# Two x loads of the third block moved ahead of a gain row's load in SyncE's queue

## The chip, the cores and the metric
The kernel runs on all 8 cores of one Trainium2 chip. Each core computes one element of the batch, with the same program and its own x and mem; there is no traffic between cores. The time is the device time of the slowest core in microseconds (us).

## What is computed
One layer of an encoder trunk, per batch element: x is 2048 tokens by 1024, mem is 256 by 1024, all float32.

```
h = rmsnorm(x, g_mix_pre);  proj = h @ w_in            # fq, fk, fv, gate, cq, ck, cv
y = [rmsnorm(forgetting_attention), rmsnorm(chunked_attention)]
x = x + rmsnorm(y @ w_out, g_mix_post)                 # site "mix"
h = rmsnorm(x, g_mem_pre);  y = cross_attention(h, mem_n) @ w_mo
x = x + rmsnorm(y, g_mem_post)                         # site "mem"
h = rmsnorm(x, g_ff_pre);   y = square(relu(h @ w_ff1)) @ w_ff2
x = x + rmsnorm(y, g_ff_post)                          # site "ff"
```

Both attentions of the first step have 8 heads of 64; the cross-attention has 4 heads of 256; the MLP's hidden width is 4096.

## The kernel before
The 2048 tokens go through in four blocks I = 0 to 3 of 512 tokens, each in four tiles t of 128 tokens. The work is a list of units that `schedule` (L265) makes and `weave` (L234) puts in an order written out by hand in `ORDER` (L38). Each engine's program walks the same list and does its share of each unit, so the list sets the order of work on TensorE (PE), ScalarE (ACT) and VectorE (DVE). Semaphores join the engines: each wait is written where the operand is used. GpSimd (POOL) only issues the weight loads, and SyncE (SP) the loads of x, mem and the gain rows and the stores.

The units that matter here, in the order of the list around the edit:

- `kw`, `vw` fold weights of the cross-attention in the first block. Their results lie in four slabs (1 MB each) and are also stored to HBM by `store_folded` (L1572) for the later blocks.
- `sc` (PE L879, ACT L1064): scores of the cross-attention of block 0, tile t, half h. ("sc", 0, 3, 0) is the last reader of the slab ("q", 0, 0). PE's products out of that slab are named `bank<-arena,actT`.
- `op` (PE L860, ACT L1043, DVE L1392): an output projection; DVE multiplies by the gain row held in `gbc`, which `row_loaded` (L664) waits for. `gbc` (128 x 1024 float32, in three parts) holds the row of one site at a time; SP loads the next row when DVE has read the former.
- `sa`: a score product of the attention on PE, then the exponential on ACT (L1027). `sb`: the product with the values (PE L845).
- `xa`, `xb`, `tr` with "mix": the first norm of an x tile of a later block. `xa` squares and sums the tile on ACT (L968, then two small ones L970 and L972), `xb` scales it on DVE (L1240), `tr` transposes it on PE (L724) and DVE evacuates (L1264). The x tiles of the third block (J = 2) are handled while block 0 is in its MLP.
- `f1`: one of 32 column groups of the MLP's first product: 8 matmuls 128x512 on PE, the relu on ACT (L1086), the square on DVE (L1444).

In the list the relevant stretch reads: four `sa` of the second block (the last attention head pair), ("xa", "mix", 2, 0), the transposes of block 0 for its MLP, eight `sb`, four `sa`, ("f1", 0, 0), ("xa", "mix", 2, 1), ("f1", 0, 1) to ("f1", 0, 3), ("tr", "mix", 2, 0), four `sb`, ("f1", 0, 4) and so on; ("xa", "mix", 2, 2) stands behind ("f1", 0, 4) and ("xa", "mix", 2, 3) behind ("f1", 0, 13). ("f1", 0, 2) writes the PSUM bank that the first of these latter four `sa` used, so it waits for that one's exponential on ACT.

The x tiles pass through two staging buffers, `xstage` (L598), each 128 x 1024 float32. Together they are the memory of the slab that the list of slabs adds behind the first five (the "sixth slab", `arena[:, 24:32, :]`). Tiles 0 and 1 of block 2 can be loaded once the last owner of that slab, ("q", 0, 0), has been read (semaphore `pe_sc`) and its store has landed (`fold0`); `load_xs` (L1551) waits for both. Tiles 2 and 3 reuse the same buffers, each once `xb` of tile 0 or 1 has read it (`dv_xn`).

SP's program is one sequence. For block 0 it runs: `store_folded` (the last of its stores waits for `vw`), three loads of the g_mem_post row (each waits until DVE has used the g_mix_post row for tile 3), three loads of the g_ff_post row (each waits until DVE has used the g_mem_post row for tile 3: `dv_pg` of ("op", 0, "mem", 3, 0) and (…, 1)), then the four `load_xs(2, t)`.

Of the kernel before, what the change touches and what calls it, by code (L numbers as in the profile page):

```python
# [85 lines left out]
def attn_items(I, kind):  # L86
    if kind == "fox":
        return [(e, j) for j in range(4 * I + 4) for e in range(2)]
    return [(e, j) for j in range(max(0, 4 * I - 4), 4 * I + 4) for e in range(2)]
# [206 lines left out]
def folded_of(u):  # L296

    return ("q" if u[0] == "kw" else "mo", 0, u[1])
# [195 lines left out]
def build():  # L494
# [182 lines left out]
    def xr(I, t):  # L677
        return (xres_last if I == NSB - 1 else xres)[:, t, :]

    def xs_buf(J, t):  # L680
        return xres[:, t, :] if J == 0 else xsecond[t] if J == 1 and t >= 2 else xstage[t % 2]

    def xs_ready(J, t):
        if J == 0:
            return d[f"xf{t}"], 16
        if J == 1 and t >= 2:
            return d[f"xt{t}"], 16
        return d[f"xs{t % 2}"], 16 * (1 if J == 1 else 2 * J - 2 + t // 2)

    def slab_buf(key):  # L690
        return wsl[slab_at[key][0]]

    def slab_sem(key):
        b, uses = slab_at[key]
        return d[f"w{b}"], 16 * uses
# [478 lines left out]
    def spilled(key):  # L1174
        return d[f"fold{DIRECT.index(key)}"], 16
# [372 lines left out]
    def sp_program(eng):  # L1548
        sp = Once(eng)

        def load_xs(J, t):  # L1551
            if J == 2 and t < 2:
                sp.wait_ge(s["dv_xn"], n["dv_xn", ("mix", 1, t)])
                before = T["last_of"].get(EX)
                if before is not None:
                    end = T["slab_end"][before]
                    sp.wait_ge(s[end[0]], n[end])
                    if before in DIRECT:
                        sp.wait_ge(*spilled(before))
            elif J >= 2:  # L1560
                sp.wait_ge(s["dv_xn"], n["dv_xn", ("mix", J - 1, t + 2) if t < 2 else ("mix", J, t - 2)])
            rows = slice((4 * J + t) * 128, (4 * J + t + 1) * 128)
            eng.dma_start(out=xs_buf(J, t), in_=x_d[rows, :]).then_inc(xs_ready(J, t)[0], 16)

        def load_xr(I, t):
            eng.dma_start(out=xr(I, t), in_=x_d[(4 * I + t) * 128:(4 * I + t + 1) * 128, :]).then_inc(d[f"xr{t}"], 16)

        def load_gbc(dram, part):
            c0, c1 = GBC_PARTS[part]
            eng.dma_start(out=gbc[:, c0:c1], in_=dram[:, c0:c1]).then_inc(d[f"gbc{part}"], 16)  # L1570

        def store_folded():  # L1572
            for key in DIRECT:
                for u in SEQ:
                    if u[0] in ("kw", "vw") and folded_of(u) == key:
                        sp.wait_ge(s[T["ev"][u]], n[T["ev"][u], u])
                kind, _, h = key
                eng.dma_start(out=folded_d[kind][h].rearrange("p (k n) -> p k n", n=512), in_=slab_buf(key)).then_inc(spilled(key)[0], 16)

        for t in range(4):  # L1580
            eng.dma_start(out=xres[:, t, :], in_=x_d[t * 128:(t + 1) * 128, :]).then_inc(d[f"xf{t}"], 16)
        eng.dma_start(out=cf32[:], in_=consts_d[:, 0:256]).then_inc(d["cf"], 16)
        sp.wait_ge(d["fq3"], 16)
        for t in range(4):
            load_xs(1, t)
        sp.wait_ge(*slab_sem(("in", 0, "ck")))
        eng.dma_start(out=RT, in_=relt_d).then_inc(d["RT"], 16)
        sp.wait_ge(*slab_sem(("in", 0, "cv")))
        sp.wait_ge(s["dv_xn"], n["dv_xn", ("mix", 1, 3)])
        for mt in range(2):  # L1590
            eng.dma_start(out=memx[mt], in_=mem_d[mt * 128:(mt + 1) * 128, :]).then_inc(d[f"mem{mt}"], 16)
        for part in range(3):
            load_gbc(g_mix_post_d, part)
        for I in range(NSB):
            if I == 0:
                store_folded()
            elif I + 2 < NSB:
                sp.wait_ge(s["pe_f2"], n["pe_f2", (I - 1, 3, 1, 3)])
                sp.wait_ge(s["dv_pg"], n["dv_pg", (I, "mix", 3, 1)])
                for t in range(2):  # L1600
                    load_xs(I + 2, t)
            if I + 1 < NSB:
                for site, dram in (("mix", g_mem_post_d), ("mem", g_ff_post_d)):
                    for part in range(3):
                        sp.wait_ge(s["dv_pg"], n["dv_pg", (I, site, 3, min(part, 1))])
                        load_gbc(dram, part)
            if I + 2 < NSB:
                for t in range(2 if I else 0, 4):
                    load_xs(I + 2, t)
            if I == NSB - 2:  # L1610

                sp.wait_ge(s["pe_pv"], n["pe_pv", (I + 1, "fox", 3) + attn_items(I + 1, "fox")[-1]])
                for t in range(4):
                    load_xr(I + 1, t)
                sp.wait_ge(s["pe_pv"], n["pe_pv", (I + 1, "chk", 3) + attn_items(I + 1, "chk")[-1]])
                eng.dma_start(out=gbc_last, in_=g_mix_post_d).then_inc(d["gbc_last"], 16)
                sp.wait_ge(s["dv_pg"], n["dv_pg", (I + 1, "mix", 3, 1)])
                eng.dma_start(out=gbc_last, in_=g_mem_post_d).then_inc(d["gbc_last"], 16)
            row = g_mix_post_d if I + 2 < NSB else g_ff_post_d
            if I + 1 < NSB:  # L1620
                for part in range(2):
                    sp.wait_ge(s["dv_fg"], n["dv_fg", (I, part + 1, 2)])
                    load_gbc(row, part)
            for t in range(4):
                rows = slice((4 * I + t) * 128, (4 * I + t + 1) * 128)
                c0 = 0
                if (I, t) == LAST:
                    sp.wait_ge(s["dv_fh"], n["dv_fh", LAST])
                    eng.dma_start(out=out_d[rows, 0:512], in_=xr(I, t)[:, 0:512]).then_inc(d["st_half"], 16)
                    c0 = 512  # L1630
                sp.wait_ge(s["dv_fo"], n["dv_fo", (I, t)])
                eng.dma_start(out=out_d[rows, c0:D], in_=xr(I, t)[:, c0:D]).then_inc(d[f"st{t}"], 16)
                if t == 0 and I + 1 < NSB:
                    sp.wait_ge(s["dv_fg"], n["dv_fg", (I, 3, 2)])
                    load_gbc(row, 2)
            if I + 2 < NSB:
                for t in range(4):
                    sp.wait_ge(d[f"st{t}"], 16 * (I + 1))
                    load_xr(I + 1, t)
        for t in range(4):  # L1640
            sp.wait_ge(d[f"st{t}"], 16 * NSB)
        sp.wait_ge(d["st_half"], 16)
# [6 lines left out]
    with es:  # L1649
        block = es.enter_context(nc.Block())  # L1650
        block.tensor(pe_program)
        block.scalar(act_program)
        block.vector(dve_program)
        block.gpsimd(pool_program)
        block.sync(sp_program)
# [38 lines left out]
```

## Time and profile before
| | us |
|---|---|
| median of 3 runs (1062.61 to 1064.25) | 1063.11 |
| the profiled execution | 1063.18 |
| its span on the slowest core (core 7) | 1061.6 |
| spans of the 8 cores | 1050.4 to 1061.6 |
| PE busy | 1004.9 (95%) |
| ACT busy | 601.8 (57%) |
| DVE busy | 543.7 (51%) |

The span runs from the first to the last instruction of a core; the profiled execution's time is 1.6 us longer than the span of its slowest core. Busy PE includes pipelined matmuls and is no measure of how near PE is to its peak. A chain of work is followed back from the last instruction, at each step to what released it; idle time is put down to what ended last.

### The profile page before, as it was taken

To read this page: it belongs to the slowest core of one execution; us is meant where nothing else is said; L and a number is where in the kernel's file an instruction comes from. 1 tells how busy PE (TensorE), PEld (TensorE's weight loads), DVE (VectorE), ACT (ScalarE), POOL (GpSimd) and SP (SyncE) were. 2 spreads that over 40 slices of the span, in tenths; PEclk is the share of its full clock that TensorE was granted. 3 is DMA by queue.
4 is the path that set the end of the run, shared out by engine and by line. 5 is a ranking of instruction groups with operands and counts; after the bars stand their busy time and mean duration, and the time that the engine had idled before them with its cause. 6 is when DMAs were issued, how large, how long until landed. Compare 5 with 4: busy or idle time off the path is not lost.

```text
span 1061.6 us, 23815 instructions; the slowest of 8 cores (1050.4 to 1061.6 us)
## 1 busy us (share of the span) xinstructions
PE 1004.9 (95%) x7824; PEld 590.3 (56%) x7824; DVE 543.7 (51%) x1313; ACT 601.8 (57%) x1494; POOL 94.5 (9%) x131
## 2 busy tenths in 40 slices
PE   3799989988999999999999999999999999999997
PEld 2344654443446776444444777444444666664686
DVE  3436777484654334657555333655547564375313
ACT  3434576785544457797455336799967655444212
POOL 4000100010100000001101000000000010110000
PEclk9899999999999999999999999999999999999999
DMA  9994897878965976559996868765689777999922
GB/s 142 181 203 66 127 136 160 178 110 175 150 116 90 168 132 163 187 121 151 173 155 103 148 122 126 242 158 91 111 118 201 120 185 183 138 156 198 175 60 80
DMA packets 93653, 153.90 MB, mean 145 GB/s; under 512 B 11872, under 2 KB 78176, under 8 KB 87264
## 3 DMA queue, kind: packets, MB, share of 16 engines
q0 software_dynamic: 81008, 116.42, 68.3%
q1 hardware_dynamic: 12240, 35.79, 9.8%
q8 instruction: 67, 1.10, 0.4%
q14 instruction: 50, 0.41, 0.1%
q10 hardware_dynamic: 288, 0.19, 0.1%
HBM read 243.63 MB, written 12.58 MB: 241 GB/s over the span
## 4 chain that ended last, share of the span: by engine, by line
PE 77%; ACT 8%; DMA 6%; issue 4%; DVE 3%; SPq 0%; ACTq 0%; POOL 0%; DVEq 0%; POOLq 0%
PE bank L714 51%; PE bank L920 19%; PE bank L845 4%; ACT pt L1027 4%; DMA arena<-x 3%; DMA xres<-x 1%; PE bank L724 1%; DMA wsl<-w_in 1%; DMA wsl<-w_mqT 1%; ACT junk L957 1%; ACT junk L1047 1%; PE bank L857 1%; PE bank L896 0%; ACT arena L1073 0%; ACT arena L968 0%
## 5 line engine op out<-in xcount | busy, mean ns | idle before, releaser
L714 PE MATMUL bank<-actT,wsl 128*128 128x512 bf16 x1280 | 295.3, 385 | 11.9 <-DVE qz L1296 3.6
L714 PE MATMUL bank<-wsl,actT 128*128 128x512 bf16 x928 | 214.1, 379 | 3.1 <-DVE arena L1403 1.2
L714 PEld LDWEIGHTS bank<-actT,wsl 128*128 128x128 bf16 x1280 | 122.7, 99 | 158.6 <-issue 26.3
L920 PE MATMUL bank<-wsl,arena 128*128 128x256 bf16 x1792 | 207.4, 273 | 0.6 <-DVE ckT L1303 0.2
L920 PEld LDWEIGHTS bank<-wsl,arena 128*128 128x128 bf16 x1792 | 171.5, 98 | 28.3 <-issue 5.9
L1027 ACT ACTIVATE pt<-bank,biasI 128x512 bf16<-128x512 f32 (+3 forms) x288 | 159.0, 641 | 20.9 <-PE bank L714 11.6
L714 PEld LDWEIGHTS bank<-wsl,actT 128*128 128x128 bf16 x928 | 86.2, 98 | 104.7 <-issue 12.1
L1444 DVE TENSOR_TENSOR arena<-f32p 128x512 bf16<-128x512 f32 x128 | 87.5, 691 | 97.7 <-ACT f32p L1086 97.1
L1086 ACT ACTIVATE f32p<-bank 128x512 f32<-128x512 f32 x128 | 75.7, 599 | 102.1 <-PE bank L714 95.4
L1027 ACT ACTIVATE pt<-bank,small 128x128 bf16<-128x128 f32 (+3 forms) x192 | 85.5, 529 | 55.7 <-PE bank L845 37.4
L1545 POOL DMA_DIRECT2D wsl<-w_ff x56 | 40.0, 715 | 385.6 <-PE bank L714 260.1
L1353 DVE TENSOR_TENSOR pt<-pt,cbf 128x128 bf16<-128x128 bf16 x192 | 38.6, 222 | 52.4 <-ACT pt L1027 50.0
L1099 ACT ACTIVATE junk<-bank 128x256 bf16<-128x256 f32 x64 | 24.0, 384 | 63.2 <-PE bank L920 63.2
L714 PE MATMUL bank<-qz,fkT 64*128 64x512 bf16 (+3 forms) x320 | 52.4, 348 | 5.1 <-DVE arena L1403 1.9
L1047 ACT ACTIVATE junk<-bank 128x512 bf16<-128x512 f32 x64 | 38.4, 600 | 31.1 <-PE bank L714 30.3
L1353 DVE TENSOR_TENSOR pt<-pt,E 128x256 bf16<-128x256 bf16 (+1 forms) x120 | 30.7, 264 | 42.5 <-ACT pt L1027 41.0
L845 PEld LDWEIGHTS bank<-fv,pt 128*128 128x128 bf16 x1008 | 39.1, 97 | 21.8 <-issue 15.9
L845 PE MATMUL bank<-fv,pt 128*128 128x65 bf16 x1008 | 46.4, 193 | 4.5 <-ACT pt L1027 2.2
L1403 DVE TENSOR_TENSOR arena<-bank,gbc 128x512 f32<-128x512 f32 x48 | 33.0, 689 | 28.8 <-ACT junk L1047 24.0
L724 PE MATMUL bank<-cbf,arena 128*128 128x128 bf16 x336 | 27.9, 231 | 19.0 <-DVE arena L1240 15.7
L1264 DVE TENSOR_TENSOR actT<-bank,small 128x1024 bf16<-128x1024 bf16 x32 | 38.6, 1218 | 1.7 <-PE bank L724 1.7
L1419 DVE SCALAR_TENSOR_TENSOR xres<-arena,stat,xres 128x512 f32<-128x512 f32 x48 | 33.9, 747 | 8.7 <-DMA xres<-x 4.4
(172 smaller groups left out, 1065.4 us busy)
## 6 DMA issues: line engine op xcount, KB each, us to landing
wsl<-w_ff POOLq DMA_DIRECT2D x56, 1024.0 KB, 13.3
wsl<-w_in POOLq DMA_DIRECT2D x13, 1024.0 KB, 11.5
wsl<-w_out POOLq DMA_DIRECT2D x8, 1024.0 KB, 9.0
xres<-x SPq DMA_DIRECT2D x12, 512.0 KB, 7.2
arena<-x SPq DMA_DIRECT2D x12, 512.0 KB, 10.1
out<-xres SPq DMA_DIRECT2D x12, 512.0 KB, 4.8
wsl<-folded_k POOLq DMA_DIRECT2D x5, 1024.0 KB, 7.0
wsl<-folded_v POOLq DMA_DIRECT2D x5, 1024.0 KB, 7.2
```

The source lines that it names most:

```text
L714: inst = eng.matmul(out, lhsT=l, rhs=r, start=(first and i == 0), stop=(last and i == len(pairs) - 1))
L724: inst = eng.transpose(b[:, c, :], xn[:, c * 128:(c + 1) * 128], ident_bf)
L845: inst = eng.matmul(O[:, t * VW:t * VW + 65], lhsT=pt_of(u)[:, t * 128:(t + 1) * 128], rhs=vt[:, 2 * m + e, 0:65], start=(j == first and t ...
L920: inst = eng.matmul(b[:, c0:c0 + 256], lhsT=arena[:, kg * 16 + i, t * 128:(t + 1) * 128], rhs=wt[:, i, :], start=(opens and i == 0), stop= ...
L1027: eng.activation(out=pt_of(u)[:, n0:n1], in_=bank_of(u)[:, n0:n1], func=AF.Exp, bias=bias, scale=1.0).then_inc(s["ac_ex"], 1)
L1047: eng.activation(out=junk[:, 0:512], in_=bank_of(u)[:, :], func=AF.Square, accum_out=post_col(site, t, h)).then_inc(s["ac_ps"], 1)
L1086: eng.activation(out=rl[:], in_=bank_of(u)[:, :], func=AF.Relu).then_inc(s["ac_rl"], 1)
L1264: eng.tensor_tensor(out=dst[:, :, t * 128:(t + 1) * 128], in0=b, in1=gb, op=ALU.mult).then_inc(s["dv_tr"], 1)
L1353: inst = eng.tensor_tensor(out=P[:, c0:c0 + w], in0=P[:, c0:c0 + w], in1=mk, op=ALU.mult)
L1419: inst = eng.scalar_tensor_tensor(out=xs, in0=op_tmp(("op", I, site, t, h)), scalar=post_col(site, t, 4), in1=xs, op0=ALU.mult, op1=ALU.add)
L1444: eng.tensor_tensor(out=arena[:, f, :], in0=rl[:], in1=rl[:], op=ALU.mult).then_inc(s["dv_f1"], 1)
L1545: eng.dma_start(out=slab_buf(key), in_=slab_src(key)).then_inc(slab_sem(key)[0], 16)
```

## The change
In SP's program the loads of x tiles 0 and 1 of the third block, which stood behind both gain rows of block 0, stand between the two: behind the g_mem_post row and ahead of the g_ff_post row. Tiles 2 and 3 stay where they were. Nothing is added or removed on any engine, no wait is written anew, and blocks 1 to 3 are as before (in block 1 tiles 0 and 1 already went ahead of its rows).

```diff
                     for part in range(3):
                         sp.wait_ge(s["dv_pg"], n["dv_pg", (I, site, 3, min(part, 1))])
                         load_gbc(dram, part)
+                    if I == 0 and site == "mix":
+                        for t in range(2):
+                            load_xs(2, t)
             if I + 2 < NSB:
-                for t in range(2 if I else 0, 4):
+                for t in range(2, 4):
                     load_xs(I + 2, t)
```

## Rows read from the trace of the kernel before
**Rows 1.** The page's part on the chain: shares by engine.
```profile
PE 77%; ACT 8%; DMA 6%; issue 4%; DVE 3%; SPq 0%; ACTq 0%; POOL 0%; DVEq 0%; POOLq 0%
```
**Rows 2.** The chain that ended last, 195 to 275 us: start, duration, what.
```profile
232.58 1.55 SPq L1570
...
234.28 10.21 DMA arena<-x
```
**Rows 3.** Timeline of ACT, 210 to 262: start, duration, instruction, [idle before <-releaser].
```profile
236.67 2.42 ACT L1027 ACTIVATE pt<-bank,biasI 128x512 bf16<-128x512 f32 x4 [1.02 <-PE bank L845]
244.63 1.06 ACT L968 ACTIVATE arena<-arena 128x1024 bf16<-128x1024 f32 x1 [5.55 <-DMA arena<-x]
...
246.31 2.21 ACT L1027 ACTIVATE pt<-bank,biasI 128x512 bf16<-128x512 f32 x4
...
255.63 1.05 ACT L968 ACTIVATE arena<-arena 128x1024 bf16<-128x1024 f32 x1
```
**Rows 4.** Timeline of PE, the same stretch.
```profile
239.93 3.63 PE L714 MATMUL bank<-actT,wsl 128*128 128x512 bf16 x16
247.14 5.30 PE L714 MATMUL bank<-actT,wsl 128*128 128x512 bf16 x16 [3.59 <-ACT pt L1027]
```
**Rows 5.** Windows: five engines' busy time, then granted clock, DMA share, GB/s.
```profile
202.00:204.00 2.00, 2.00 (x12) 0.90 (x10) 1.05 (x5) 2.00 (x8) 0.00 (x0) 1.00 1.04 360
...
206.00:208.00 2.00, 2.00 (x11) 0.92 (x10) 0.75 (x2) 0.96 (x4) 0.00 (x0) 1.00 1.19 240
...
240.00:244.00 4.00, 3.56 (x16) 1.41 (x16) 0.00 (x0) 0.00 (x0) 0.00 (x0) 1.00 1.11 289
...
248.00:252.00 4.00, 4.00 (x13) 1.55 (x12) 1.93 (x5) 3.42 (x9) 0.00 (x0) 0.63 0.50 146
```
**Rows 6.** PE's last product from slab ("q", 0, 0), in PE's timeline.
```profile
199.75 1.89 PE L714 MATMUL bank<-arena,actT 128*128 128x512 bf16 x8
```
**Rows 7.** SP's gain row loads: g_mem_post (durations ns, first and last start), g_ff_post.
```profile
L1570 SPq DMA_DIRECT2D gbc<-rows x3: 375/742/1419, 197.9 to 199.9; - x3
...
226.66 7.47 SPq L1570 DMA_DIRECT2D gbc<-rows  x3
```
**Rows 8.** Timeline of DVE: first uses of the g_mem_post row; scaling of tile 0.
```profile
208.84 0.69 DVE L1403 TENSOR_TENSOR arena<-bank,gbc 128x512 f32<-128x512 f32 x1 [1.53 <-DMA gbc<-rows]
210.21 0.18 DVE L1426 RECIPROCAL stat<-stat 128x4 f32<-128x4 f32 x1 [0.67 <-ACT arena L1073]
...
246.48 0.75 DVE L1240 TENSOR_SCALAR arena<-arena,stat 128x1024 bf16<-128x1024 f32 x1 [7.03 <-ACT stat L972]
```
**Rows 9.** DMA issues in windows near 197.9 and 247, and overall: KB, us to landing.
```profile
folded_v<-wsl SPq DMA_DIRECT2D x1, 1024.0 KB, 7.4
gbc<-rows SPq DMA_DIRECT2D x1, 256.0 KB, 8.5
...
arena<-x SPq DMA_DIRECT2D x1, 512.0 KB, 4.0
...
fkT<-x SPq DMA_DIRECT2D x4, 512.0 KB, 16.9
```
**Rows 10.** Spans of cores 0 and 5.
```profile
core 0: 1056.2 us, clock 0.995
...
core 5: 1058.3 us, clock 0.995
```
**Rows 11.** Timeline of PE on core 0, then on core 5: the same two groups.
```profile
233.79 3.40 PE L714 MATMUL bank<-actT,wsl 128*128 128x512 bf16 x15 [0.16 <-issue]
242.80 5.59 PE L714 MATMUL bank<-actT,wsl 128*128 128x512 bf16 x16 [5.61 <-ACT pt L1027]
...
240.43 3.63 PE L714 MATMUL bank<-actT,wsl 128*128 128x512 bf16 x16
246.20 3.61 PE L714 MATMUL bank<-actT,wsl 128*128 128x512 bf16 x16 [2.14 <-ACT pt L1027]
```
**Rows 12.** Timeline of ACT, 493 to 511: a tile of the fourth block.
```profile
507.63 1.06 ACT L968 ACTIVATE arena<-arena 128x1024 bf16<-128x1024 f32 x1 [6.50 <-DMA arena<-x]
```

## The prediction
> **What bounds the kernel now.** I read the profile's page first. PE is busy for 95% of the span (the table above) and holds 77% of the chain that ended last; DMA holds 6% [rows 1]. So time comes off only where PE stands still or runs at the lower clock, and the 6% of DMA say that in a few places a transfer does that. Then I read the chain in order of time. Between long stretches of PE there is one piece of exactly this edit: SP issues the g_ff_post row's last part, then the load of x tile 0 of block 2 (10.21 us from issue to landing) [rows 2], ACT squares it, one exponential, PE [rows 3, 4]. The reader is to see that the chain goes through a load whose start hangs on its place in SP's queue.
>
> The timelines give the sizes. ACT ends four exponentials at 236.67 + 2.42 = 239.09 and begins the tile at 244.63, 5.55 of idle put down to the load [rows 3]. Behind the tile in ACT's order stand four exponentials, the first of which frees the bank of ("f1", 0, 2). PE does ("f1", 0, 0) and (0, 1) from 239.93 to 243.56 and then stands for 3.59 us until that exponential [rows 4]. After it PE is slow as well: the next 16 matmuls take 5.30 us where the 16 before took 3.63, and the windows show a granted clock of 0.63 in 248 to 252 against 1.00 in 240 to 244: a mixture of the two levels, 1.2 and 2.4 GHz [rows 4, 5]. So the late tile costs PE 3.59 + (5.30 - 3.63) = 5.3 us on core 7.
>
> **The change part by part.**
> *The two loads.* Their waits are the last read of the slab and the landing of its store. The last read is the eight matmuls that start at 199.75 and end at 201.64 [rows 6]; the store belongs to the first of the four of `store_folded`, all of which SP has issued before the g_mem_post row. Of that row SP issues the first load at 197.9 and the last at 199.9, for 0.7 us [rows 7], so it is free: the x loads go out at about 201.7 instead of 234.28, 32.6 us earlier. How long they take there no row shows. The bounds are the fastest load of an x tile in the trace, 4.0 us, and the median of the slowest group, 16.9 [rows 9]: landing at 205.7 to 218.6, when ACT wants the tile at 239.1. Even the upper bound leaves 20.5 us of cover. The second tile goes the same way. ACT's idle of 5.55 is gone in either case.
>
> *What is late next at that place.* ACT then squares at 239.1 and reaches the exponential 1.68 us later (as 244.63 to 246.31 [rows 3]), at 240.8, and it ends about 0.6 us later, at 241.4. PE wants the bank at 243.56, so 2.2 us of cover remain and the gap closes wholly, not in part. Without a gap the clock has no reason in these rows to fall: PE was at 1.00 until the gap [rows 5]. PE then runs the 16 matmuls from 243.56 to 247.2, and what stood at 252.4 stands at 247.2.
>
> *What moves with it.* Four instructions of SP change places; their issue costs are the same and off every path. The three g_ff_post loads no longer have anything ahead of them that could be late: the first goes out at 226.66 [rows 7], when the x loads have been out for 25 us. POOL's queue is passed by nothing. Weight loads are issued upon PE's progress, so they shift along with PE, except those already out at 243: they have been issued and get less time, 5.3 us less. None of them is waited for by PE in that stretch: between 239.93 and 260 PE's only long idle is the one named.
>
> *The third tile.* It goes into the first buffer and is issued once DVE has scaled tile 0: before at about 247.3 (246.48 + 0.75 and a little [rows 8]), now 5.5 us earlier, at about 241.8. ACT squares it at 255.63 with no idle before it [rows 3], and by the sum would want it at 250.3. From the rows its landing takes between 4.0 us, as this very load took, and 10.2, as the load of tile 0 took in traffic [rows 2, 9]: 245.8 to 252.0. So the cost is between 0 and 1.7 us. I take 0: the traffic that made tile 0 slow contained the 1 MB of these two tiles, which is now gone from there, and the load that stands nearest took 4.0.
>
> *The traffic at 202 to 210.* There the 1 MB of x joins a busy stretch: 240 to 360 GB/s with the engines' share over 1.0 [rows 5]. At these rates 1 MB takes 2.9 to 4.4 us. The one thing near that is urgent is the g_mem_post row, for which DVE waits already (1.53 us before 208.84 [rows 8]). Its three loads stand ahead of the x loads in the same queue of SP, and the landings follow the order of issue: the 1 MB store that goes out just ahead takes 7.4 us and lands at 204.9, the row's first part takes 8.5 from 197.9 and lands at 206.4 [rows 7, 9]. So the least cost is nothing. The most is that x takes its full share first: the row comes 4.4 us late; 0.7 us of that are covered, as DVE idles so long before 210.21 anyway [rows 8]; 3.7 us remain. I take 0, by the order of the landings, and keep 3.7 for the range.
>
> A gain is excluded in neither of the two places: traffic taken out of 234 to 247 may free the loads around it, but no engine waits for them there, so it brings nothing.
>
> The Trainium skill, "DMA: Bandwidth & Descriptors", section "Queues, rings and completion order", says that each DMA engine goes round the queues that have work, and that completion is not first-in first-out per issuing engine. By the first half, SP's mem row is not hurt but POOL's weight load is, which is not urgent; by the second, my order of landings is no guarantee, and the row could be up to 3.7 us late, which would make 1061.6. That is the rival named third below. The landings in this trace agree with order so far (204.9, then 206.4).
>
> *Is it paid to the end?* The 8 cores are an experiment of nature, as each has a stall of its own size. From the start of ("f1", 0, 0) to the end core 0 needs 1056.2 - 233.79 = 822.4 us, core 5 needs 1058.3 - 240.43 = 817.9, core 7 1061.6 - 239.93 = 821.7 [rows 4, 10, 11]. Their stall costs, as above, are 5.61 + (5.59 - 3.63) = 7.6, 2.14 + 0 = 2.1 and 5.3 us. Taken off: 814.8, 815.8, 816.4. A spread of 4.5 us shrinks to 1.6. So the stall goes into the end one for one, and nothing later takes it back. The later wait of ACT for a tile of the fourth block (6.50 us [rows 12]) hangs on a load issued upon PE's and DVE's progress, so it moves along.
>
> *The sum.* Core 7: 1061.6 - 5.3 = 1056.3. Core 5 gains little, 1058.3 - 2.1 = 1056.2, and is level with it; core 0 goes to 1048.6. The other five cores repeat the pattern of two such groups with gaps from 2.7 to 4.9 us, and by the same sum all of them end at 1053.2 or earlier. The slowest core is at 1056.3; with the 1.6 us around the span the profiled execution would take **1057.9 us**. It stands 0.07 us over the median of the runs, which I leave out.
>
> **The rivals.**
> 1. *The third tile is late instead.* For it: its lead is only some 8.5 us and one load nearby took 10.2. Against: its own took 4.0. It gives up to 1.7 us back, 1059.6, and with tile 3 late by as much the double, 1061.3.
> 2. *A later stage takes it up: no change.* The wait at 507.63 or one like it would have to end at a fixed time, whatever PE does. For it: there are such waits on loads (6.50 us). Against: the cores' sums above. It gives 1063.1.
> 3. *The g_mem_post row comes late.* For it: DVE waits for it already, and the stretch is full. Against: the order of landings. It gives 1058.5 to 1061.6.
> 4. *Slower.* The same row, but far later: if the x traffic held it for as long as the slowest x loads took in place of its own 8.5, 16.9 - 8.5 = 8.4 us later, less 0.7 of cover, 7.7 are lost and 5.3 won: 2.4 us net, 1065.5. It decides from a row over 6.0 us later (5.3 + 0.7). Against: less than the whole 1 MB at the lowest rate there (4.4 us) does not reach that.
> 5. *It doesn't do what it says.* SP's new first wait could be late, and hold the row behind it. The last read is at 201.64 and the next row's turn at 226.7, so 25 us speak against it. I fold it into case 2.
>
> **How the numbers follow.** The forecast case 0.68, rival 1 0.12, rival 2 (with 5) 0.09, rival 3 0.08, rival 4 0.03. The likeliest is the forecast, 1057.9; its own range is 1056.3 (the slowest core's remainder 816.4 falls to the least of the three, 814.8: 1.6 lower) to 1059.3 (two cores level at the top, and landings that differ by a us or so). To leave out no more than 2 in 10, the upper end goes to 1061.0, which takes in rivals 1 and most of 3. A change of 0.2%, 2.1 us, is about what a measurement of this kernel can tell from none: faster means under 1061.0. Faster: 0.68 + 0.12 and most of 0.08 = 0.87. Same: 0.10. Slower: 0.03.
>
> **What would show it.** In the profile after: the x loads go out at about 202 and the g_ff_post row directly behind; ACT has no idle before the first L968 near 239; PE's f1 products run on from 240 to 247 with no gap, 32 matmuls at 0.227 us each, and the granted clock stays 1.00 in 244 to 252; core 5 gains some 2 us, core 0 over 7. The time from the start of f1 to the end comes to 814 to 817 on every core. Wrong would be: a longer idle of DVE for the g_mem_post row before 206 to 209, with f1 starting later; an idle of ACT before the third tile near 250; or cores that gain at 247 and lose it again by the end, which would show in that remainder.

## The result and the profile after

The changed kernel takes 1060.7 us (median of 14 runs), the kernel before 1064.35 us (14 runs beside them). The ratio is 0.9958 with a 95% interval of 0.994 to 0.9976: faster by 0.42%, about 4.5 us, with 2.6 to 6.4 inside the interval. The forecast was 1057.9, a ratio of 0.9950, with a range of 1056.3 to 1061.0. In some executions the cores of one die (0 to 3, or 4 to 7) hold a lower granted clock and the time is some per cent longer: ratios leave these out, and for experiments 5 to 8, where cores 0 to 3 were so in every execution, no ratio is given and times are those of cores 4 to 7, where these kept their clock.

The profiled execution is not the median one: 1062.64 us, span 1061.1, and its slowest core is core 0, not core 7. The answer by core:

```profile
core 0: 1061.1 us, clock 0.992
core 1: 1049.6 us, clock 0.999
...
core 3: 1045.9 us, clock 0.998
...
core 7: 1060.5 us, clock 0.996
```

Which core is slowest changes from run to run, so below cores are compared by stretches, not by their number.

The queue of SP on core 0 first (start, duration, instruction), which answers to [rows 2, 7]:

```profile
197.37 0.32 SPq L1578 DMA_DIRECT2D folded_v<-wsl  x1
197.79 1.97 SPq L1570 DMA_DIRECT2D gbc<-rows  x3
201.64 0.80 SPq L1563 DMA_DIRECT2D arena<-x  x2
230.80 6.95 SPq L1570 DMA_DIRECT2D gbc<-rows  x3
245.88 10.51 SPq L1563 DMA_DIRECT2D arena<-x  x2
```

The x loads go out at 201.64, as soon as the slab is free. Now ACT and PE where the stall was, in their timelines, which answer to [rows 3, 4]:

```profile
240.89 2.42 ACT L1027 ACTIVATE pt<-bank,biasI 128x512 bf16<-128x512 f32 x4 [1.02 <-PE bank L845]
243.18 1.07 ACT L968 ACTIVATE arena<-arena 128x1024 bf16<-128x1024 f32 x1
```
```profile
244.15 7.08 PE L714 MATMUL bank<-actT,wsl 128*128 128x512 bf16 x32
251.94 7.07 PE L714 MATMUL bank<-actT,wsl 128*128 128x512 bf16 x32
```

ACT has no idle before the tile (5.55 before). PE does the first 32 matmuls of f1 in one piece of 7.08 us, where it took 3.63 + 3.59 of idle + 5.30 = 12.5. The windows show the granted clock at 1.00 there (0.63 before [rows 5]):

```profile
244.00:248.00 4.00, 4.00 (x22) 1.78 (x19) 1.89 (x6) 3.82 (x10) 0.00 (x0) 1.00 1.07 186
248.00:252.00 4.00, 4.00 (x38) 2.29 (x37) 1.65 (x3) 2.61 (x7) 0.00 (x0) 1.00 0.47 139
```

So far all is as forecast. But 30 us earlier something is new. The chain that ended last on core 0 now runs through the g_mem_post row:

```profile
197.37 0.32 SPq L1578
...
198.79 14.07 DMA gbc<-rows
...
213.02 0.06 DVE arena L1403
...
214.78 0.61 DVE arena L1403
...
215.52 0.60 PE bank L714 x2
```

The row's last part takes 14.07 us to land, and DVE and PE stand for it (DVE's timeline, then PE's):

```profile
210.07 0.69 DVE L1403 TENSOR_TENSOR arena<-bank,gbc 128x512 f32<-128x512 f32 x1 [6.61 <-DMA gbc<-rows]
213.02 0.69 DVE L1403 TENSOR_TENSOR arena<-bank,gbc 128x512 f32<-128x512 f32 x1 [2.20 <-DMA gbc<-rows]
```
```profile
199.62 1.89 PE L714 MATMUL bank<-arena,actT 128*128 128x512 bf16 x8
...
213.86 0.37 PE L714 MATMUL bank<-qz,fkT 64*128 64x512 bf16 x1 [2.51 <-DVE arena L1403]
215.52 0.60 PE L714 MATMUL bank<-qz,fkT 64*128 64x384 bf16 x2 [1.29 <-DVE arena L1403]
```

The clock falls behind that idle, which costs a little more: 16 matmuls of PE that take 3.62 us on core 7 of the kernel before (first line) take 4.60 on core 0 (second).

```profile
212.99 3.62 PE L714 MATMUL bank<-wsl,actT 128*128 128x512 bf16 x16
...
216.93 4.60 PE L714 MATMUL bank<-wsl,actT 128*128 128x512 bf16 x16
```

The windows of core 0:

```profile
212.00:216.00 4.00, 0.85 (x3) 0.30 (x3) 2.87 (x10) 1.05 (x5) 0.00 (x0) 0.94 1.13 252
216.00:220.00 4.00, 4.00 (x27) 2.11 (x27) 3.83 (x10) 3.46 (x8) 0.00 (x0) 0.63 1.15 197
```

A stretch that both kernels have measures this: from the start of the product ("sc", 0, 3, 0) [rows 6] to the start of ("f1", 0, 0) [rows 4]. No work in it differs. I call it the **row stretch**, and what follows from f1's start to the core's end the **remainder**:

| kernel (one profile, 8 cores) | row stretch, us | mean | cores over 41 us | mean remainder, us |
|---|---|---|---|---|
| before | 40.2 to 40.5 | 40.3 | 0 | 820.7 |
| changed | 40.2 to 47.1 | 42.8 | 6 | 815.6 |

The remainder falls by 5.1 us on the mean of the cores; the row stretch grows by 2.5. That is rival 3 of the prediction, at a size that varies by core from 0 to 7 us in this profile. How much of it the executions without a profile show is taken up at the end.

### The profile page after: what moved, and what is told of

Same layout as the page of the kernel before. It is cut to its first block, busy times and chain, and to the rows that moved or that the text cites. A ratio compares the mean times of both kernels' runs of the same rounds, so it can differ in the third digit from the quotient of the medians.

```text
span 1061.1 us, 23815 instructions; the slowest of 8 cores (1045.9 to 1061.1 us)
## 1 busy us (share of the span) xinstructions
PE 1005.9 (95%) x7824; PEld 590.5 (56%) x7824; DVE 543.4 (51%) x1313; ACT 602.1 (57%) x1494; POOL 94.5 (9%) x131
## 4 chain that ended last, share of the span: by engine, by line
PE 79%; ACT 7%; DMA 6%; issue 4%; DVE 3%; POOL 0%; ACTq 0%; SPq 0%; DVEq 0%; POOLq 0%
PE bank L714 53%; PE bank L920 19%; PE bank L845 5%; ACT pt L1027 4%; PE bank L724 2%; DMA xres<-x 1%; DMA gbc<-rows 1%; DMA wsl<-w_mqT 1%; DMA wsl<-w_in 1%; DMA arena<-x 1%; ACT junk L957 1%; PE bank L857 1%; ACT arena L1073 0%; PE bank L896 0%; DVE arena L1403 0%
## 5 line engine op out<-in xcount | busy, mean ns | idle before, releaser
L714 PE MATMUL bank<-actT,wsl 128*128 128x512 bf16 x1280 | 291.5, 381 | 6.8 <-DVE qz L1296 3.6
L714 PE MATMUL bank<-wsl,actT 128*128 128x512 bf16 x928 | 218.2, 384 | 3.2 <-DVE arena L1403 1.9
L1353 DVE TENSOR_TENSOR pt<-pt,E 128x256 bf16<-128x256 bf16 (+1 forms) x120 | 30.7, 264 | 42.5 <-ACT pt L1027 40.9
## 6 DMA issues: line engine op xcount, KB each, us to landing
wsl<-w_ff POOLq DMA_DIRECT2D x56, 1024.0 KB, 12.5
```

Of the source, the lines that this page charges most:

```text
L714: inst = eng.matmul(out, lhsT=l, rhs=r, start=(first and i == 0), stop=(last and i == len(pairs) - 1))
L1353: inst = eng.tensor_tensor(out=P[:, c0:c0 + w], in0=P[:, c0:c0 + w], in1=mk, op=ALU.mult)
```

## The experiments

Two theories stood against each other. Mine: the early x traffic delays the g_mem_post row, and this gives part of the gain back. The rival: the row's lateness is the cores' own variation, and the x loads have nothing to do with it.

**1. The changed kernel again**, as the base for the next three, on their chip.

> The changed kernel once more, on the same chip as the other three, as their base. Both theories: 3 to 5 us under the kernel before.

Measured: ratio 0.9963 (0.9939 to 0.9987), median 1061.56 against 1066.38. The row stretch is 40.4 to 46.3 us, mean 43.6, again over 41 on 6 cores; mean remainder 815.1. The late row shows again in a second profile.

**2. The x loads wait for the row's landing.**

```
                     if I == 0 and site == "mix":
+                        for part in range(3):
+                            sp.wait_ge(d[f"gbc{part}"], 32)
                         for t in range(2):
                             load_xs(2, t)
```

> Edit: as changed, but SP waits until the three parts of the g_mem_post row have landed before it issues the two x loads. Theory (the x traffic delays the row, and this gives back part of the gain): DVE's waits for the row in 190 to 222 us fall back to the 1.5 to 5.7 us of before (changed kernel: 4.1 to 10.6), the time from the start of the product (sc, 0, 3, 0) to the start of f1 comes back to 40.2 to 40.3 us on every core (changed: 40.2 to 47.1), and the gap behind the first 16 matmuls of f1 stays closed, since the x tiles still land some 20 us before ACT wants them. The time falls by 1.5 to 3.5 us under the changed kernel's, to 1057 to 1059. Rival (the row's delay is variation of the cores' starts, not the x traffic): the waits for the row stay at 4 to 10 us and the time stays within 1 us of the changed kernel's.

Measured: ratio 0.9945 (0.9918 to 0.9972), median 1058.78. The row stretch is 40.3 to 40.6 us on 7 cores. On core 7, what DVE waits for the row (us, times), then the loads in SP's timeline:

```profile
  DMA gbc<-rows: 4.1, 2
```
```profile
193.19 2.72 SPq L1570 DMA_DIRECT2D gbc<-rows  x3
203.71 0.87 SPq L1563 DMA_DIRECT2D arena<-x  x2
```

On core 2 the row was late all the same: 43.0 us, with the x loads not yet out (landings 11.1 to 12.4 us). So both theories hold something. With the x loads beside it the row is late on most cores; without them it can be late too, but was on only one core of 24 in the profiles of this kernel and of the one before (two profiles of it). The time falls by about as much as expected, but the interval does not part it from the changed kernel's.

**3. Half the traffic: tile 0 alone goes early.**

```
                     if I == 0 and site == "mix":
-                        for t in range(2):
-                            load_xs(2, t)
+                        load_xs(2, 0)
             if I + 2 < NSB:
-                for t in range(2, 4):
+                for t in range(2 if I else 1, 4):
```

> Edit: only x tile 0 goes ahead of the g_ff_post row, tile 1 stays behind it. Theory: half the traffic at 202 us, so about half the delay of the row: sc to f1 start 40.2 to 44 us, mean about 41.5 (changed: mean about 43). Tile 1 is issued at about 234 and lands by 241 to 245, when ACT wants it at about 243.3, so up to 2 us may come back there. Time between the changed kernel's and 2 us under it. Rival (own start variation): sc to f1 start as in the changed kernel, and with tile 1 late the time is up to 2 us over it.

Measured: ratio 0.9926 (0.9902 to 0.995), median 1057.97; row stretch 40.2 to 44.4 us, mean 42.5, over 41 on 5 cores. The gap in f1 stays closed, so tile 0 alone carried the gain. The time is within what the theory expected. The profile is not clear: the mean stretch was to be about 41.5 and is 42.5, against 43.6 in experiment 1, but the eight cores lie 4 us apart, so their mean does not tell half the delay from nearly all of it.

**4. The traffic by itself.** The kernel before, with the two tiles read once more at the early place; the loads that count stay late. The declaration of the two new semaphores is left out here. SP also waits for the extra loads before those that count.

```
+                    if I == 0 and site == "mix":
+                        end = T["slab_end"][T["last_of"][EX]]
+                        sp.wait_ge(s[end[0]], n[end])
+                        sp.wait_ge(*spilled(T["last_of"][EX]))
+                        for t in range(2):
+                            rows = slice((8 + t) * 128, (9 + t) * 128)
+                            eng.dma_start(out=xstage[t], in_=x_d[rows, :]).then_inc(d[f"ex{t}"], 16)
+            if I == 0:
+                for t in range(2):
+                    sp.wait_ge(d[f"ex{t}"], 16)
```

> Edit: the kernel before, with the two x tiles read once more at the early place (1 MB extra, into the same buffers); the loads that count stay behind the g_ff_post row. It takes the disputed cost by itself. Theory: the stall of 2 to 8 us at f1 stays as before and the row is late as in the changed kernel: sc to f1 start 40.2 to 47 us with a mean of about 43, time 1.5 to 4 us over the kernel before. Rival: sc to f1 start at 40.3 us, time as before within 1 us.

Measured: row stretch 40.2 to 44.9 us, mean 42.8, over 41 on 5 cores, and the mean remainder stays that of before, 820.0. The gap in f1 is there on 7 of 8 cores. On core 3 both stalls stand side by side in PE's timeline:

```profile
198.33 1.89 PE L714 MATMUL bank<-arena,actT 128*128 128x512 bf16 x8
211.86 0.37 PE L714 MATMUL bank<-qz,fkT 64*128 64x512 bf16 x1 [1.79 <-DVE arena L1403]
213.52 0.60 PE L714 MATMUL bank<-qz,fkT 64*128 64x384 bf16 x2 [1.29 <-DVE arena L1403]
...
242.04 3.63 PE L714 MATMUL bank<-actT,wsl 128*128 128x512 bf16 x16
251.31 5.04 PE L714 MATMUL bank<-actT,wsl 128*128 128x512 bf16 x16 [5.64 <-ACT pt L1027]
```

So the traffic makes the row stretch long with the rest of the kernel as before. The time says less: ratio 1.002 (0.9997 to 1.0044), that is +2.1 us, with no change just inside the interval. The expected 1.5 to 4 us over the kernel before are not shown. The mean of the cores' spans over the runs behind the ratio shows nothing: 1057.5 us against 1057.8.

The next four ran on another chip, and their times are those of cores 4 to 7 alone.

**5. The row goes ahead of the last store.** The x loads stay at their early place, with all their traffic; the row leaves some 15 us sooner.

```
             for key in DIRECT:
+                if key == DIRECT[-1]:
+                    for part in range(3):
+                        sp.wait_ge(s["dv_pg"], n["dv_pg", (0, "mix", 3, min(part, 1))])
+                        load_gbc(g_mem_post_d, part)
                 for u in SEQ:
...
-                    for part in range(3):
+                    for part in range(0 if I or site != "mix" else 3, 3):
```

> Edit: as changed, and the three g_mem_post loads go ahead of the last 1 MB store of the folded weights, at about 183 us instead of 198; the x loads go out at 202 as in the changed kernel, with the same traffic. Theory (the x traffic costs only through the g_mem_post row's lateness): the row has landed by about 196, DVE never waits for it (0 to 1 us per core instead of 3 to 11), and from the product (sc, 0, 3, 0) to the start of f1 every core takes 39 to 40.3 us; the gap in f1 stays closed; time 1056.5 to 1059, 2 to 4 us under the changed kernel. Rival (the traffic at 202 hurts by another way as well, for instance a weight load or the engines' own reads and writes of the on-chip memory): this stretch stays at 41 to 47 us on several cores although DVE does not wait for the row.

Measured: row stretch 40.2 to 40.8 us on all 8 cores, no wait of DVE for the row, remainder 813.7 to 816.1 on cores 4 to 7. The slowest of these four cores takes 1055.2 us (median of 11 runs) against 1061.8 before; the changed kernel was not timed on this chip. In these rows the traffic at 202 costs nothing once the row is out of its way: no other path by which it hurts shows.

**6. Twice the traffic.** The extra 1 MB goes from HBM to HBM, into a tensor that nothing reads; its declaration and a wait for it at the end of SP's program are left out here.

```
                         for t in range(2):
                             load_xs(2, t)
+                        eng.dma_start(out=spare_d[:, :], in_=x_d[1536:1792, :]).then_inc(d["ex0"], 16)
```

> Edit: as changed, with one more 1 MB transfer (HBM to HBM, into a tensor that nothing reads) right behind the two x loads. Theory: the traffic next to the row doubles, so the row is later still: the stretch from (sc, 0, 3, 0) to f1 has a mean over the cores of 44 to 47 us (changed: 42.8 and 43.6), time 1 to 4 us over the changed kernel. Rival (own variation): mean 43 us, time as changed within 1 us.

Measured: mean 43.0 us over 8 cores, over 41 on 5 of them; 42.5 on cores 4 to 7. The expected mean of 44 to 47 is missed: in the profile the delay is no larger than with 1 MB. The times do not say the same. The slowest of cores 4 to 7 takes 1060.2 us (median of 5 runs), 5.0 over experiment 5 on the same chip and only 1.6 under the kernel before. So a delay in proportion to the bytes is not shown, and that the further bytes cost nothing is not shown either.

**7. The kernel before, profiled again.**

> The kernel before, profiled a second time, to see how far its stretch from (sc, 0, 3, 0) to f1 varies by itself. Theory: 40.2 to 40.5 us on at least 6 of 8 cores, as in the first profile (8 of 8). Rival (own variation): four cores or more over 41 us, as in the changed kernel.

Measured: 40.2 to 40.7 us on 8 of 8 cores. The rival in its pure form falls: 16 of 16 cores of the kernel before have no long row stretch, 12 of 16 of the changed one have.

**8. POOL's weight load out of the row's way too.** As experiment 2, and in POOL's program:

```
+            if key == ("f1", 0, 1):
+                for part in range(3):
+                    pool.wait_ge(d[f"gbc{part}"], 32)
```

> Edit: SP's x loads wait for the g_mem_post row's landing, as in e1_row_landed, and so does POOL's weight load for f1 columns 4 to 7, which before goes out 1 us ahead of the row and is wanted 50 us later. Theory (any traffic beside the row makes it late, POOL's weights too): the row lands in 6 to 8 us instead of 8 to 11, DVE's waits for it fall to 0 to 3 us, the stretch from (sc, 0, 3, 0) to f1 is 40.0 to 40.3 on all cores, also where e1 showed 43.0 on one; time 0 to 1.5 us under e1. Rival: the same as e1, one or two cores over 41 us.

Measured: row stretch 40.2 to 40.5 us on all cores, and DVE never waits for the row. Its landing on core 5, in DMA issues (KB each, us to landing):

```profile
gbc<-rows SPq DMA_DIRECT2D x1, 256.0 KB, 5.9
gbc<-rows SPq DMA_DIRECT2D x2, 128.0 KB, 6.1
```

The same loads on core 0 of the changed kernel, beside the weight load and the x tiles:

```profile
arena<-x SPq DMA_DIRECT2D x2, 512.0 KB, 14.8
...
wsl<-w_ff POOLq DMA_DIRECT2D x1, 1024.0 KB, 20.9
folded_v<-wsl SPq DMA_DIRECT2D x1, 1024.0 KB, 8.2
gbc<-rows SPq DMA_DIRECT2D x1, 256.0 KB, 12.1
gbc<-rows SPq DMA_DIRECT2D x2, 128.0 KB, 13.5
```

So on these cores the row's first part takes 5.9 us with neither beside it, 8.5 with the weight load [rows 9], 12.1 with both; the 1 MB store that SP issues ahead of it was there in all three. By core the median landing of the three parts is 4.9 to 6.3 us here, 7.0 to 10.4 in the two profiles of the kernel before and 8.0 to 13.1 in the two of the changed one. The first two ranges are apart, the last two overlap. The slowest of cores 4 to 7 takes 1054.4 us (median of 7 runs), level with experiment 5.

**9. Experiment 5 again, on a third chip, for a ratio.**

> The kernel of e4_row_first once more (x loads early, g_mem_post row ahead of the last folded store). Theory (the x traffic costs only through the row): 40.2 to 40.8 us from (sc, 0, 3, 0) to f1 on every core, no wait of DVE for the row, 5 to 8 us under the kernel before and 1.5 to 4 us under the changed one. Rival (e4's die was quiet because the other one was slowed): the stretch is over 41 us on several cores, time as changed.

Measured: ratio 0.9938 (0.9915 to 0.9962), median 1065.49 against 1074.06; row stretch 40.3 to 40.5 us on all cores, and DVE never waits for the row. PE's timeline on core 6:

```profile
197.14 1.89 PE L714 MATMUL bank<-arena,actT 128*128 128x512 bf16 x8
209.50 0.45 PE L714 MATMUL bank<-qz,fkT 64*128 64x384 bf16 x2 [0.63 <-DVE arena L1403]
...
237.40 7.08 PE L714 MATMUL bank<-actT,wsl 128*128 128x512 bf16 x32
```

Neither stall is left. It is clearly faster than the kernel before, by 0.62%; against the changed kernel the two intervals overlap, so that it beats this one is not shown by the times.

**10. The row early, the x loads late.** The same move of the row on the kernel before.

> Edit: the kernel before with the g_mem_post row ahead of the last folded store, and the x loads left behind the g_ff_post row. Theory: the row is early and nobody waits for it, but in the kernel before its lateness was covered, so nothing is gained: sc to f1 40.2 to 40.5 us as before, the gap of 2 to 6 us and the slower matmuls in f1 as before, time within 1.5 us of the kernel before. Rival (the row's own waits of 2 to 6 us cost time before too): 1 to 3 us under the kernel before.

Measured: ratio 1.0004 (0.9982 to 1.0026); row stretch 40.2 to 40.7 us, and the gap in f1 is back on 6 of 8 cores, up to this on core 0:

```profile
232.28 3.63 PE L714 MATMUL bank<-actT,wsl 128*128 128x512 bf16 x16
242.52 5.85 PE L714 MATMUL bank<-actT,wsl 128*128 128x512 bf16 x16 [6.62 <-ACT pt L1027]
```

The row's move alone shows no gain. Before the change its lateness was covered; only with the x loads early does its place matter.

## Why the prediction was right or wrong, point by point

- **What bounds the kernel there: right.** The stall of PE in f1 was the late tile; with the tile early it closed wholly, on every core, and with it went the slower matmuls, which the granted clock of 0.63 in 248 to 252 had shown and the 1.00 after does not. 32 matmuls take 7.08 us, as worked out.
- **Release and cover of the x loads: right.** They go out at 201.64 (forecast 201.7) and take 14.8 us on core 0, near the forecast's upper bound of 16.9; the cover of 20 us swallows that.
- **The third tile: right.** ACT waited for it on one core of eight, for 0.50 us; the bounds were 0 and 1.7.
- **Paid to the end: right.** The remainder was to be 814 to 817 us on every core and is 814.3 to 817.8, one core being 0.8 over. The mean falls by 5.1.
- **The traffic at 202 to 210: wrong.** This is the step "I take 0, by the order of the landings, and keep 3.7 for the range". The order held, as far as these rows tell: on core 0 the row's parts landed at 210 to 213 and the x tiles behind them, at about 216. The conclusion did not follow from it. The transfer that lands first was slowed all the same by those behind it (experiment 4: the row stretch grew to 42.8 us on the mean in the kernel before with that traffic added). The row stretch grew by 2.5 us on the mean of the cores in this profile and 3.3 in the next, up to 6.8 on one core. That it does so by way of the row is shown by experiment 5, where the same traffic leaves 40.2 to 40.8. The upper end of 3.7 was also too low for a core, since it had neither the clock that falls behind PE's new idle nor the chance that the row is slowed over its whole flight.
- **The rule of the Trainium skill** ("DMA: Bandwidth & Descriptors", section "Queues, rings and completion order": the engines go round the queues that have work) was read too narrowly. The forecast let it protect the row. What the runs show is that the weight load of the other queue already slowed the row (8.5 us with it, 5.9 without), in agreement with going round the queues.
- **The slowest core: fragile.** The sum went by core 7 and core 5 of one profile, as if the number of a core carried its stall from run to run. It doesn't: in the changed kernel's profile core 0 is slowest and core 5 has the third shortest span. In experiments 4 and 10, where the tile is late again, 1 and 2 of the 8 cores have no such gap in f1.
- **The total: in the range, but not by the case that it was forecast for.** The likeliest case (0.68) has the row cost nothing, and the profiles show rival 3 (0.08, 1058.5 to 1061.6); 1060.7 lies in that rival's range and 0.3 us inside the stated one. That it stands so near the edge is in part the base: the kernel before took 1064.35 us in the runs beside, 1.2 more than when the forecast was made. The measured ratio laid on the 1063.18 of the profile gives 1058.7, which either case allows. The forecast gain was 5.3 us and about 4.5 were measured.
- **What the row cost in the runs without a profile: less.** In the profile the two stretches together gain 5.1 - 2.5 = 2.6 us on the mean of the cores, and not 4.5. The mean of the eight cores' spans helps to see why. It is given here for each kernel's profiled execution and for the other runs behind its ratio (with their standard error):

| kernel | profiled, us | other runs, us | row stretch over 40.3 in the profile |
|---|---|---|---|
| changed | 1055.1 | 1052.6 (0.3) | 2.5 |
| changed again (1) | 1054.9 | 1053.1 (0.5) | 3.3 |
| one tile (3) | 1054.2 | 1051.3 (0.4) | 2.2 |
| traffic alone (4) | 1059.4 | 1057.3 (0.6) | 2.5 |
| row landed first (2) | 1051.4 | 1052.4 (0.6) | 0.4 |
| row first again (9) | 1056.2 | 1055.4 (0.4) | 0.0 |
| row first, x late (10) | 1058.1 | 1062.9 (0.9) | 0.1 |

In the four kernels with a late row the profiled execution lies 1.9 to 2.9 us above the others, about what the row stretch has grown by; in the three others it lies 1.0 and 4.7 below them and 0.8 above. On the chip of experiments 1 to 4 the kernel before has 1057.8 (0.4): in the other runs experiment 1 stands 4.8 below it, experiment 2 5.5, and experiment 4 0.6 below and not above. From these numbers I estimate that the early traffic gave back 0 to 2 us in a run without a profile, and not 2.5 to 3.3. Whether the recording of a profile itself helps to make the row late was not tried. Experiment 6, with twice the traffic, is the exception: on the mean of cores 4 to 7 its other runs stand 2.9 us (0.5) over those of experiment 5, and the row stretch of its profile has grown by 2.2 there.

**What stays open:** why a row that stands ahead in the same queue is slowed by what stands behind, whether the delay grows with the bytes, how much of it a run without a profile has and why it has less, and why it hits some cores and spares others. Whether the cores' shared memory or each core's own DMA engines are the place was not tried, as all cores run one program.

## What to carry to other kernels

When a load is moved ahead, look at what is in flight at its new place and is waited for, not only at when it lands: the 1 MB that was 32 us early for its own reader was in time to slow a 512 KB row that had hardly any slack (0.7 us). Its place ahead in the queue did not protect it here. If the reader has cover to spare, let the moved load wait for the urgent one, or send the urgent one earlier; both cost a few lines here, and each alone kept the row stretch at 40 us on nearly every core.

## What the runs showed of the hardware that was not expected

- Behind a 1 MB store, a 256 KB load took 5.9 us; 8.5 with a 1 MB load of another queue in flight as well; and 12.1 with two 512 KB loads behind it in its own queue in addition (one core of one profile each; the ranges by core stand with experiment 8).
- In the profiles the mean row stretch was 42.5 us with 0.5 MB behind the row, 42.8 and 43.6 with 1 MB, 43.0 with a further 1 MB; single cores of one profile lie up to 7 us apart.
- The granted clock fell to 0.63 in 216 to 220 us after PE had been busy for 0.85 us of the 4 before, so in the profile the late row was paid for twice, in idle and in slower matmuls, as the late tile had been.
